# The second layer's projections on rows that are not normed: the root multiplied where accumulators are taken, and the first output gate block ahead of turning the decays

## Chip, cores and metric

One core of one Trainium2 chip runs the whole program. The metric is the device time of an execution in microseconds (us), the median of several runs. Traces come from one profiled execution.

## What is computed

1024 tokens of 1024 features pass three layers: a first block (chunked attention, spatial gating, a gated feed-forward part), a hybrid second block (an mLSTM of four heads beside window attention), and a third (convolution and neighbourhood attention). The change stands at the seam between the first two:

```python
def first_block(...):
    ...
    h = h + (jax.nn.silu(g) * up) @ w_ffn_out[l]
    return rmsnorm(h, norm_final)

def _hybrid_layer(x, p_i, w_in, ...):
    u = x @ w_in
    m_qk, m_v, m_o, m_gates, a_q, a_k, a_v = jnp.split(u, cuts, axis=-1)
    h_m = _mlstm_group(m_qk, m_v, m_o, m_gates, ...)
    h_a = _window_gqa(a_q, a_k, a_v, attn_sink)
    mix = jnp.concatenate([h_m, h_a], axis=-1) @ w_out
    x = _layer_norm(ALPHA * x + mix, ln1_g, ln1_b)
    ...

def _mlstm_group(qk, v, o, gates, ...):
    qk = jax.nn.silu(_centred_dwconv(qk, conv_w, conv_b))
    q, k = jnp.split(qk, 2, axis=-1)
    g = (gates + b_gate)...
    h_fwd = _mlstm_scan(q, k, vh, g[0], jax.nn.log_sigmoid(g[2]))
    h_bwd = flip(_mlstm_scan(flip(q), flip(k), flip(vh), flip(g[1]), flip(jax.nn.log_sigmoid(g[3]))))
    h = h_fwd + h_bwd
    ...
    return (h * norm_g * jax.nn.sigmoid(o.astype(jnp.float32))).astype(v.dtype)
```

The layer's input `x` is `h` with each token's row multiplied by its inverse root mean square (the root) and each feature by its gain `norm_final`. It goes into every projection `x @ w_in`, and, times ALPHA, into the residual.

## The kernel before

Everything is feature-major: `h[128, 8, 1024]` is eight tiles of 128 features by 1024 tokens. A product in fp32 is made of three fp32r products: the operand is split into `x_hi` and `x_lo`, each weight block of 128 output features into `w_hi` and `w_lo`. A feature block (L459, `feature_block`) is 8 tiles x 3 products x 2 halves = 48 matmuls of 128x512 into one of two accumulators, `acc[0]` and `acc[1]`, which alternate turn by turn. A block may begin when the accumulator of the turn before the last is free (`claim` waits on `acc_free`). SyncE loads the raw weight block, POOL splits it (L3162 `w_hi`, L3166 `w_lo`); POOL starts the next split when the first matmul of a block has freed its slot (`w_used`). `feature_pair` (L501) interleaves two blocks tile by tile while the input's tiles are still being made.

The order of each engine is written by hand, one function per engine and stage. At the seam the stages are:

1. `norm_*` with mode "keep" (L639 on). VectorE adds the last feed-forward row to `h` (L762) and sums squares (L779). TensorE multiplies the sums by a matrix of 1/1024 (L580), with small matmuls around it to keep its clock up (L586); ScalarE makes the root (L667, L669). VectorE forms `normed = h * gain * root` (L815), ScalarE `x_hi` (L561) and the new `h` (L752), VectorE `x_lo` (L567).
2. `gates_*`. TensorE multiplies the pair (gate rows, and the query block of head 0), then the key block and the value block, then turns the decays `c_rows` and `m_rows` by matmul (L2221). ScalarE takes the gate rows with their bias (L2237), the query and key blocks into `conv_in` (L2228) and the value block into `vm_t` (L2232), each a copy from the accumulator. VectorE copies the forget rows (L2270), makes log-sigmoids with ScalarE's help (L2239, L2241, L2281), runs four scans (L2286, L2287), forms the decay rows, and convolves query and key (L2342 the first tap, L2345 the other four).
3. `mlstm_*`, once per head. TensorE turns keys and values (L2372, L2377), multiplies the states' products (L2388), the scores (L2396), the output gate block, blocks of the next head and rows of `w_out` for the head before (taken by `add_row`, L1093). VectorE scales keys (`k_decayed`, L2532) and weights (`w_own`, L2539, L2544), decays queries (`q_past`, L2548) and sums the states step by step (`past`, L2560, L2562), convolves the next head's query (L2345), normalises the head's output (L2584 to L2615) and multiplies it by the output gate (`take_mix`, L2512). The products for `past` pass through four PSUM banks in turn. ScalarE loads rows of decays from DRAM (L2351), makes exponentials, SiLU (L2449) and the sigmoid of the output gate straight from its accumulator (L2455), and copies accumulators.
4. `window_*`. Four pairs of attention heads; ScalarE copies each pair's queries from the accumulator, scaled by 0.125 (L2672).

A copy on ScalarE ends by freeing the accumulator (`then_inc(acc_free[s], 1)`); the engines that use the copy wait for that same count.

Of the kernel before, what the change touches and what calls it, by code (L numbers as in the profile page):

```python
# [20 lines left out]
ALU = mybir.AluOpType  # L21
# [61 lines left out]
class Chain:  # L83
# [16 lines left out]
    def reset(self):  # L100
        self.sync()
        if self.n:
# [10 lines left out]
          ("eps6", 1), ("eps5", 1)]  # L113
# [72 lines left out]
def mixer_program(nc, x_t, blocks, n_blocks, params, consts, bias_1, bias_2, bias_3, sgu_rows, sgu_w, p_t,  # L186
                  out_t):

    with ExitStack() as ctx:
# [83 lines left out]
        r_rows = at("r_rows", 182.25, [64, TOK])  # L273
        q_rows = at("q_rows", 186.25, [64, TOK])
        masks = at("masks", 190.5, [P, 2, P])
        head_par = at("head_par", 191.5, [P, HEAD_PAR])
        stats = at("stats", 191.5625, [P, 64])
        head_cols = at("head_cols", 191.8125, [P, M_HEADS, 64])
        own = at("own", 192.8125, [P, 64])
        ends_all = at("ends_all", 193.0625, [P, 2, M_HEADS, 16])  # L280
        norm_gain = at("norm_gain", 193.5625, [P, 1])
        ends = at("ends", 193.625, [64, 16])
        before = at("before", 193.75, [64, TT])
# [9 lines left out]
        past = at("past", 182.25, [P, 2, TT, 132])  # L293
        h_tok = at("h_tok", 124, [P, TT, P])
        mix_t = at("mix_t", 194.25, [P, TOK])
# [6 lines left out]
        local.scores = at("window_scores", 190, [P, 2, 2, 392])  # L302
# [76 lines left out]
        q_exp = sem("q_exp")  # L379
        head_ready, r_out, r_in = sem("head_ready"), sem("r_out"), sem("r_in")  # L380
# [1845 lines left out]
        def conv_input(act, t, part):  # L2226
            s = await_acc(act, t)
            act.activation(conv_in[:, part, 4:TOK + 4], acc[s], ACT.Copy).then_inc(acc_free[s], 1)  # L2228

        def take_value(act, t):  # L2230
            s = await_acc(act, t)
            act.activation(vm_t[:, :], acc[s], ACT.Copy).then_inc(acc_free[s], 1)  # L2232

        def gates_scalar(act, t, ch):
            act.dma_start(masks[:, :, :], consts[:, 2 * P:4 * P].rearrange("p (a b) -> p a b", b=P)).then_inc(mask_in, 16)
            s = await_acc(act, t)
            act.activation(gate_rows[:, :], acc[s], ACT.Identity, bias=col("gate_b")).then_inc(acc_free[s], 1)  # L2237
# [5 lines left out]
            conv_input(act, t, 0)  # L2243
            conv_input(act, t, 1)
            take_value(act, t)
# [3 lines left out]
            act.dma_start(ends_dram, ends[:, :]).then_inc(r_out, 16)  # L2249
            s = await_acc(act, t)  # L2250
# [15 lines left out]
        def gates_vector(dve, t, ch):  # L2266
            s = t.turn % 2
            pass_acc(t)
            dve.wait_ge(acc_free[s], t.count(f"acc{s}"))
            ch.link(dve.tensor_copy(f_rows[:, :], gate_rows[64:128, :]))  # L2270
            ch.link(dve.memset(carry[:, :], 1.0))
            ch.sync()
            ch.link(dve.tensor_scalar(log_f[:, :], f_rows[:, :], -1.0, None, ALU.mult))
            ch.sync()
            dve.tensor_tensor(soft[:, :], f_rows[:, :], log_f[:, :], ALU.max).then_inc(rows_done, 1)
            ch.link(dve.memset(carry[0:32, 0:TOK:P], 0.0))
            ch.link(dve.memset(carry[32:64, P - 1:TOK:P], 0.0))
            ch.link(dve.memset(before[:, :], 0.0))
            dve.wait_ge(soft_ready, t.next("soft_ready"))

# [4 lines left out]
            for at_ in (forward, backward):  # L2285
                ch.link(dve.tensor_tensor_scan(m_rows[at_], log_f[at_], gate_rows[at_], 0.0, ALU.add, ALU.max))  # L2286
                ch.link(dve.tensor_tensor_scan(b_rows[at_], carry[at_], log_f[at_], 0.0, ALU.mult, ALU.add))  # L2287
            ch.sync()
            ch.link(dve.tensor_tensor(r_rows[:, :], b_rows[:, :], m_rows[:, :], ALU.subtract))
            last = (slice(P - 1, TOK, P), slice(0, TOK, P))  # L2290
            for way, rows in enumerate((slice(0, 32), slice(32, 64))):
# [9 lines left out]
                              before[:, :].unsqueeze(2).to_broadcast([64, TT, P]), ALU.add).then_inc(rows_done, 1)  # L2301
            ch.link(dve.memset(conv_in[:, :, 0:4], 0.0))
# [63 lines left out]
        def head_tensor(pe, t, head):  # L2366
# [51 lines left out]
            if head:  # L2418
                mix_rows(pe, t)
                turn_keys_and_values()  # L2420
                feature_block(pe, t)
            else:
                feature_block(pe, t)
                turn_keys_and_values()
# [18 lines left out]
        def head_scalar(act, t, ch, head):  # L2443
# [9 lines left out]
            def output_gate():  # L2453
                s = await_acc(act, t)
                act.activation(o_gate[:, :], acc[s], ACT.Sigmoid).then_inc(acc_free[s], 1)  # L2455

# [14 lines left out]
            if head:  # L2471
                split_mix(act, t)
                take_value(act, t)
# [5 lines left out]
                conv_input(act, t, 0)  # L2479
                pass_acc(t)  # L2480
                output_gate()
            else:
                conv_silu(0, 0)
                output_gate()
# [4 lines left out]
                conv_input(act, t, 0)  # L2489
                take_values()  # L2490
                own_weights()
                pass_acc(t)
            if head < M_HEADS - 1:
                conv_silu(head + 1, 0)
            act.wait_ge(cols_ready, t.next("cols_ready"))
# [5 lines left out]
            conv_input(act, t, 1)  # L2501
# [8 lines left out]
        def take_mix(dve, t):  # L2510
            dve.wait_ge(num_full, t.next("num"))
# [4 lines left out]
        def head_vector(dve, t, ch, head, taken):  # L2516
# [4 lines left out]
            if head:  # L2521
                take_mix(dve, t)
                conv_part(dve, ch, taken, 1)
                pass_acc(t)
# [24 lines left out]
            if not head:  # L2549
                pass_acc(t)  # L2550
            query_taken = pass_input(t)
# [21 lines left out]
            if head:  # L2573
                pass_acc(t)
            key_taken = pass_input(t)
            if head < M_HEADS - 1:
                take_par(dve, ch, t, head + 1)
                conv_part(dve, ch, query_taken, 0)
            for p in range(TT // 2):
# [37 lines left out]
            return key_taken  # L2617
# [47 lines left out]
        def window_scalar(act, t, ch):  # L2665
# [3 lines left out]
            for n in range(HEAD_PAIRS):  # L2669
                act.dma_start(local.bias[:, :, 0:3 * P], bias_2[n]).then_inc(bias_in, 16)  # L2670
                s = await_acc(act, t)
# [903 lines left out]
```

## Time and profile before

| | |
|---|---|
| median of 3 runs | 3369.52 us (3366.59 to 3370.63) |
| profiled execution, first to last instruction (its span; no other time of it is given) | 3365.2 us |
| mean granted TensorE clock | 0.991 of full speed |
| busy: PE, DVE, ACT, POOL | 96%, 58%, 32%, 49% of the span |
| chain that ended last: PE, DVE, ACT | 82%, 10%, 3% |

PE is TensorE's matmuls, DVE VectorE, ACT ScalarE, POOL GpSimd. A row of the timeline gives start, duration, engine, line, operation, tiles written and read, and in brackets how long the engine had been idle before it and what released it. The seam is the stretch from about 1400 us (the last feed-forward row) to 1530 us (head 0's output); the heads 1 to 3 follow to 1743 us, then the window phase.

### The profile page before, as it was taken

What the parts mean: (1) busy time and instruction counts of PE and PEld (TensorE: products, weight loads), DVE (VectorE), ACT (ScalarE), POOL (GpSimd) and SP (SyncE); (2) the same over time, 40 slices, a digit from 0 to 9 for tenths busy, and PEclk for the clock granted to TensorE, in tenths of its full rate; (3) what the DMA queues carried; (4) which work ended last, traced back from release to release, by engine and by line L of the source; (5) the groups of instructions that cost most, each with busy time, mean ns of one, the idle gap of its engine ahead of it and who ended that gap; (6) DMA issues with size and microseconds to landing.
All of it is one profiled execution on the core that took longest, in us unless ns stands there. A gap on an engine that the chain in (4) does not pass through costs nothing.

```text
span 3365.2 us, 41376 instructions
## 1 busy us (share of the span) xinstructions
PE 3227.0 (96%) x15482; PEld 2566.8 (76%) x15482; DVE 1946.2 (58%) x2283; ACT 1080.8 (32%) x1688; POOL 1652.5 (49%) x993
## 2 busy tenths in 40 slices
PE   8999999999999999989999999999999989999997
PEld 6776678768888888777886668888888867777775
DVE  6325546785544444688865664333333468988735
ACT  5435511042222232422224443222222342233352
POOL 5771134437767677332332137667666743333322
PEclk9999999999999999999999999999999999999999
DMA  3231114111211111121211121112111211111111
GB/s 119 106 123 58 41 47 181 44 38 44 63 50 51 49 50 62 38 72 57 88 43 32 40 82 50 51 50 60 43 59 50 77 62 33 49 43 43 49 32 69
DMA packets 59858, 201.41 MB, mean 60 GB/s; under 512 B 6880, under 2 KB 7520, under 8 KB 58720
## 3 DMA queue, kind: packets, MB, share of 16 engines
q1 hardware_dynamic: 45648, 138.43, 12.9%
q10 hardware_dynamic: 14096, 61.39, 4.9%
q8 instruction: 80, 1.31, 0.2%
q14 instruction: 34, 0.28, 0.0%
HBM read 180.39 MB, written 19.40 MB: 59 GB/s over the span
## 4 chain that ended last, share of the span: by engine, by line
PE 82%; DVE 10%; ACT 3%; issue 2%; POOL 2%; DMA 0%; ACTq 0%; DVEq 0%; POOLq 0%
PE acc L1543 27%; PE acc L459 25%; PE acc L1559 14%; PE acc L479 5%; PE acc L501 2%; PE acc L927 2%; PE acc L901 2%; DVE conv_slots L2778 1%; PE acc L551 1%; PE acc L878 1%; ACT band_probs L1042 1%; DVE h L1093 1%; DVE rstd L779 1%; DVE band_scores L997 0%; POOL w_hi L3162 0%
## 5 line engine op out<-in xcount | busy, mean ns | idle before, releaser
L3162 POOL TENSOR_TENSOR w_hi<-raw,zero 128x1024 fp32r<-128x1024 f32 x114 | 233.5, 2049 | 1249.9 <-PE acc L459 584.6
L3177 POOL TENSOR_TENSOR w_lo<-raw,w_hi 128x512 fp32r<-128x512 f32 x318 | 486.9, 1543 | 313.8 <-ACT w_hi L1634 313.4
L1093 DVE TENSOR_TENSOR h<-h,acc 128x1024 f32<-128x1024 f32 x320 | 389.9, 1220 | 277.2 <-PE acc L1559 217.0
L1634 ACT ACTIVATE w_hi<-raw 128x512 fp32r<-128x512 f32 x318 | 193.0, 626 | 552.8 <-POOL raw L3172 169.5
L3166 POOL TENSOR_TENSOR w_lo<-raw,w_hi 128x1024 fp32r<-128x1024 f32 x114 | 323.6, 2839 | 9.0
L1543 PE MATMUL acc<-x_hi,w_hi 128*128 128x512 f32 x812 | 316.3, 390 | 5.3 <-POOL w_lo L3177 2.7
L1543 PE MATMUL acc<-x_hi,w_lo 128*128 128x512 f32 x812 | 315.9, 389 | 0.0
L1543 PE MATMUL acc<-x_lo,w_hi 128*128 128x512 f32 x812 | 315.9, 389 | 0.0
L1874 DVE TENSOR_TENSOR act_g<-high_sum,acc 128x512 f32<-128x512 f32 x53 | 36.5, 688 | 417.1 <-ACT high_sum L1642 417.0
L1543 PE MATMUL acc<-t_hi,w_hi 128*128 128x512 f32 x672 | 262.2, 390 | 2.3 <-ACT snaps L1642 2.3
L459 PE MATMUL acc<-x_hi,w_hi 128*128 128x512 f32 x816 | 255.6, 394 | 6.7 <-POOL w_lo L3166 5.0
L1543 PE MATMUL acc<-t_hi,w_lo 128*128 128x512 f32 x672 | 261.5, 389 | 0.0
L1543 PE MATMUL acc<-t_lo,w_hi 128*128 128x512 f32 x672 | 261.5, 389 | 0.0
L3172 POOL TENSOR_TENSOR raw<-raw 128x512 f32<-128x512 f32 x159 | 234.7, 1476 | 52.1 <-DMA raw<-blocks 42.3
L459 PE MATMUL acc<-x_lo,w_hi 128*128 128x512 f32 x816 | 252.0, 390 | 0.0
L459 PE MATMUL acc<-x_hi,w_lo 128*128 128x512 f32 x816 | 251.9, 390 | 0.0
L2778 DVE SCALAR_TENSOR_TENSOR conv_slots<-conv_slots,par 128x1024 f32<-128x1024 f32 x120 | 227.4, 1895 | 4.1
L1559 PE MATMUL acc<-hid_hi,w_hi 128*128 128x512 f32 x696 | 214.4, 389 | 0.1
L1559 PE MATMUL acc<-hid_hi,w_lo 128*128 128x512 f32 x696 | 214.3, 389 | 0.0
L1559 PE MATMUL acc<-hid_lo,w_hi 128*128 128x512 f32 x696 | 214.2, 389 | 0.0
L459 PEld LDWEIGHTS acc<-x_hi,w_hi 128*128 128x128 f32 x816 | 151.8, 188 | 41.5 <-POOL w_lo L3166 7.4
L1543 PEld LDWEIGHTS acc<-x_hi,w_hi 128*128 128x128 f32 x812 | 152.4, 188 | 38.8 <-issue 3.9
(453 smaller groups left out, 6432.1 us busy)
## 6 DMA issues: line engine op xcount, KB each, us to landing
raw<-blocks SPq DMA_DIRECT2D x211, 512.0 KB, 3.6
raw<-blocks SPq DMA_DIRECT2D x106, 256.0 KB, 2.6
h<-x_t ACTq DMA_DIRECT2D x8, 512.0 KB, 8.5
h<-x_t ACTq DMA_DIRECT2D x2, 2048.0 KB, 13.2
gates_in<-gates_dram ACTq DMA_DIRECT2D x1, 4096.0 KB, 31.9
q_past<-q_dram ACTq DMA_DIRECT2D x8, 512.0 KB, 4.8
w_own<-r_dram ACTq DMA_DIRECT2D x8, 512.0 KB, 6.4
ple_dram<-ple ACTq DMA_DIRECT2D x1, 4096.0 KB, 12.1
```

The costliest lines, as they stand in the source:

```text
L459: ins = pe.matmul(acc[s][:, c], w[:, slot, tile, :], part[:, c], start=(n == 0 and m == 0), stop=(n == last and m == 2))
L479: ins = pe.matmul(acc[s][:, c], w[:, slot, k, :], part[:, k, c], start=(k == 0 and m == 0), stop=(k == KT - 1 and m == 2))
L501: ins = pe.matmul(acc[accs[b]][:, c], w[:, slots[b], k, :], part[:, k, c], start=(k == 0 and m == 0), stop=(k == KT - 1 and m == 2))
L1093: dve.tensor_tensor(h[:, j, :], h[:, j, :], acc[s], ALU.add).then_inc(acc_free[s], 1)
L1543: ins = pe.matmul(bank, half_tile(w, at_, k), part[:, k, :], start=(begins and k == 0 and m == 0), stop=(k == QUARTER - 1 and m == 2), ski ...
L1559: ins = pe.matmul(acc[s][:, c], half_tile(w, (first + half) % 4, 2 * j + n), part[:, c], start=(n == 0 and m == 0), stop=(n == 1 and m == 2))
L1634: act.activation(half_tile_range(w_hi, (2 * p + j) % 4), source.rearrange("p (a b) -> p a b", b=P), ACT.Copy)\
L2778: ins = dve.scalar_tensor_tensor(out=out, in0=shifted, scalar=weight, in1=out, op0=ALU.mult, op1=ALU.add)
L3162: pool.tensor_tensor(hi, raw[:, slot, :], nothing, ALU.add).then_inc(hi_split, 1)
L3166: pool.tensor_tensor(lo, raw[:, slot, :], hi.bitcast(F32), ALU.subtract).then_inc(w_split, 1)
L3172: pool.tensor_tensor(out, in0, in1, op).then_inc(sums_made, 1)
L3177: pool.tensor_tensor(half_tile_range(w_lo, at_), halves(source), half_tile_range(w_hi, at_).bitcast(F32), ALU.subtract).then_inc(half_spli ...
```

## The change

The norm between the two layers is left out as a step of its own. `x_hi` and `x_lo` are split from `h * gain` without the root, and the squares are summed beside the first products, as `raw_norm_*` already does ahead of the feed-forward part of layer 1. The root (`first_root`, one value per token, the same in every partition) is multiplied where an accumulator is taken: the takes of query, key, value, output gate and window queries go from ScalarE's copies to VectorE (`take_scaled`, `take_queries`). `h` itself is scaled by eight VectorE operations at the head of `gates_vector`. The first output gate block is multiplied ahead of the turning of the decays, not behind it, and its sigmoid is done in place on `o_gate`, ahead of the copies of the turned decays. Some buffers get other addresses in SBUF.

```diff
         def gates_tensor(pe, t):
-            feature_pair(pe, t, expect_parts(t, KT), released=True)
-            feature_block(pe, t)
-            feature_block(pe, t)
+            release_next(pe)
+            for _ in range(KT):
+                t.next("squared")
+            feature_pair(pe, t, expect_parts(t, KT), lambda: raw_mean(pe, t), KT - 2, True)
+            for _ in range(3):
+                feature_block(pe, t)
             pe.wait_ge(rows_done, 3)
...
+        def take_scaled(dve, t, out):
+            s = await_acc(dve, t)
+            dve.tensor_tensor(out, acc[s], first_root[:, :], ALU.mult).then_inc(acc_free[s], 1)
+            return acc_free[s], t.count(f"acc{s}")
...
+        def output_gate(act, t):
+            s = t.turn % 2
+            pass_acc(t)
+            act.wait_ge(acc_free[s], t.count(f"acc{s}"))
+            act.activation(o_gate[:, :], o_gate[:, :], ACT.Sigmoid).then_inc(out_gated, 1)
...
         def gates_scalar(act, t, ch):
...
-            act.activation(gate_rows[:, :], acc[s], ACT.Identity, bias=col("gate_b")).then_inc(acc_free[s], 1)
+            act.wait_ge(f_scaled, 1)
+            act.activation(f_rows[:, :], f_rows[:, :], ACT.Identity, bias=col("gate_f")[0:64, :]).then_inc(f_biased, 1)
...
-            conv_input(act, t, 0)
-            conv_input(act, t, 1)
-            take_value(act, t)
+            pass_acc(t, 3)
             act.wait_ge(rows_done, 4)
             act.dma_start(r_dram, r_rows[:, :]).then_inc(r_out, 16)
             act.dma_start(q_dram, q_rows[:, :]).then_inc(r_out, 16)
             act.dma_start(ends_dram, ends[:, :]).then_inc(r_out, 16)
+            output_gate(act, t)
...
         def gates_vector(dve, t, ch):
-            s = t.turn % 2
-            pass_acc(t)
-            dve.wait_ge(acc_free[s], t.count(f"acc{s}"))
-            ch.link(dve.tensor_copy(f_rows[:, :], gate_rows[64:128, :]))
+            for k in range(KT):
+                ch.link(dve.scalar_tensor_tensor(out=h[:, k, :], in0=h[:, k, :], scalar=small[:, 24 + k:25 + k],
+                                                 in1=first_root[:, :], op0=ALU.mult, op1=ALU.mult))
...
+            dve.tensor_tensor(f_rows[:, :], acc[s][64:128, :], first_root[64:128, :], ALU.mult).then_inc(f_scaled, 1)
+            dve.tensor_tensor(gate_rows[0:64, :], acc[s][0:64, :], first_root[0:64, :], ALU.mult).then_inc(acc_free[s], 1)
+            dve.wait_ge(f_biased, 1)
+            dve.scalar_tensor_tensor(out=soft[:, :], in0=f_rows[:, :], scalar=-1.0, in1=f_rows[:, :], op0=ALU.mult,
+                                     op1=ALU.max).then_inc(rows_done, 1)
+            query_taken = take_input(dve, t, 0)
...
             for at_ in (forward, backward):
...
+            key_taken = take_input(dve, t, 1)
...
+            take_scaled(dve, t, vm_t[:, :])
...
-            conv_part(dve, ch, pass_input(t), 0)
-            conv_part(dve, ch, pass_input(t), 1)
-            pass_acc(t)
+            conv_part(dve, ch, query_taken, 0)
+            take_scaled(dve, t, o_gate[:, :])
+            conv_part(dve, ch, key_taken, 1)
...
                 take_mix(dve, t)
                 conv_part(dve, ch, taken, 1)
-                pass_acc(t)
+                take_scaled(dve, t, vm_t[:, :])
                 add_rows(dve, t, ch)
...
-            if not head:
-                pass_acc(t)
-            query_taken = pass_input(t)
+            query_taken = take_input(dve, t, 0)
             for j in range(TT - 1):
...
+            if head:
+                take_scaled(dve, t, o_gate[:, :])
             for p in range(TT // 2):
...
-            return key_taken
+            return take_input(dve, t, 1)
...
-            norm_tensor(pe, t, (16, 34), release=True)
             gates_tensor(pe, t)
...
-            norm_scalar(act, t, ch, "keep", rows=True)
+            raw_norm_scalar(act, t, ch, "norm_final", first_root[:, :], True, ahead=lambda: kept_gain(act, ch))
             gates_scalar(act, t, ch)
...
-            norm_vector(dve, t, ch, "keep", "norm_final", rows=True)
+            raw_norm_vector(dve, t, ch, "norm_final", True)
             gates_vector(dve, t, ch)
```

On VectorE, from the last feed-forward adds (just ahead of the first row) to the query take, the order now is this (`small` holds ALPHA times the gain, L2233 is `take_scaled`, `conv_in` takes the query block):

```order
L2137 SCALAR_TENSOR_TENSOR x_lo<-h,par,x_hi 128x1024 x8
L2147 TENSOR_TENSOR rstd<-raw_squares 128x1024
L2147 TENSOR_TENSOR rstd<-rstd,raw_squares 128x1024 x6
L2286 SCALAR_TENSOR_TENSOR h<-h,small,first_root 128x1024 x8
L2288 MEMSET carry 64x1024
L2290 MEMSET carry 32x8
L2291 MEMSET carry 32x8
L2292 MEMSET before 64x8
L2294 TENSOR_TENSOR f_rows<-acc,first_root 64x1024
L2295 TENSOR_TENSOR gate_rows<-acc,first_root 64x1024
L2297 SCALAR_TENSOR_TENSOR soft<-f_rows 64x1024
L2233 TENSOR_TENSOR conv_in<-acc,first_root 128x1024
```

The products `normed` are gone; the eight scalings of `h` stand between the sums and the first take of the gates' accumulator, and the query take behind `soft`, ahead of `log_f`. The lower parts and sums now come behind all eight adds.

On ScalarE, from the decays' rows to the first SiLU of head 0, the order was this:

```order
L2249 DMA ends_dram<-ends 64x16
L2252 ACTIVATE head_cols<-acc 128x4x16
L2253 ACTIVATE head_cols<-acc 128x4x2x8
L2257 DMA ends_all<-ends_dram 128x64 x2
L2351 DMA q_past<-q_dram 128x1024
L2351 DMA w_own<-r_dram 128x1024
```

and is now this:

```order
L2266 DMA ends_dram<-ends 64x16
L2243 ACT_TABLE_LOAD
L2243 ACTIVATE o_gate<-o_gate 128x1024
L2270 ACTIVATE head_cols<-acc 128x4x16
L2271 ACT_TABLE_LOAD
L2271 ACTIVATE head_cols<-acc 128x4x2x8
L2275 DMA ends_all<-ends_dram 128x64 x2
L2375 DMA q_past<-q_dram 128x1024
L2375 DMA w_own<-r_dram 128x1024
```

The sigmoid of the output gate stood behind the first SiLU and now stands ahead of the copies and the loads.

On VectorE in heads 1 to 3, from the key's convolution (just ahead of the first row) to the sums of states, the order now is:

```order
L2233 TENSOR_TENSOR vm_t<-acc,first_root 128x1024
L1094 TENSOR_TENSOR h<-h,acc 128x1024 x8
L2546 COPY own<-head_cols 128x64
L2550 SCALAR_TENSOR_TENSOR k_decayed<-acc,own 128x1024 x2
L2557 TENSOR_TENSOR w_own<-w_own,own 128x1024 x2
L2562 TENSOR_TENSOR w_own<-w_own,masks 128x1024 x2
L2566 TENSOR_TENSOR q_past<-q_past,conv_out 128x1024 x2
L2233 TENSOR_TENSOR conv_in<-acc,first_root 128x1024
L2576 COPY past<-acc 128x129 x2
L2578 SCALAR_TENSOR_TENSOR past<-past,own,acc 128x129 x12
```

The two rows of L2233 are new on this engine: the value take ahead of the row adds, and the next head's query take ahead of `past`.

## Rows read from the trace of the kernel before

**Rows 1.** Busy time by windows, head 1: us, then each engine, PEclk, DMA, GB/s

```profile
1531.00:1602.00 71.00, 70.72 (x366) 59.09 (x365) 58.54 (x94) 19.06 (x18) 23.24 (x10) 0.98 0.19 61
```

**Rows 2.** Timeline of VectorE, last feed-forward add: start us, us, engine, line

```profile
1401.26 1.21 DVE L762 TENSOR_TENSOR h<-h,acc 128x1024 f32<-128x1024 f32 x1
```

**Rows 3.** Timeline of TensorE, seam

```profile
1442.42 0.73 PE L459 MATMUL acc<-x_hi,w_hi 128*128 128x512 f32 x2 [1.05 <-POOL w_lo L3166]
...
1466.18 0.71 PE L2221 MATMUL acc<-ident,c_rows 64*128 64x64 f32 x8 [1.72 <-DVE m_rows L2297]
...
1489.23 1.04 PE L2372 MATMUL acc<-ident,conv_out 128*128 128x128 f32 x8
...
1529.10 1.97 PE L2362 MATMUL acc<-ident,h_tok 128*128 128x128 f32 x8 [5.23 <-DVE h_tok L2615]
```

**Rows 4.** Timeline of VectorE, seam

```profile
1438.58 1.55 DVE L2270 COPY f_rows<-gate_rows 64x1024 f32<-64x1024 f32 x1 [5.61 <-ACT gate_rows L2237]
...
1446.38 3.09 DVE L2281 SCALAR_TENSOR_TENSOR log_f<-f_rows,soft 64x1024 f32<-64x1024 f32 x1 [1.95 <-ACT soft L2241]
...
1468.29 8.78 DVE L2345 SCALAR_TENSOR_TENSOR conv_out<-conv_in,head_par,conv_out 128x1024 f32<-128x1024 f32 x4
...
1486.46 0.22 DVE L2315 TENSOR_TENSOR head_cols<-head_cols,ends_all 128x64 f32<-128x64 f32 x1
1489.33 0.20 DVE L2528 COPY own<-head_cols 128x64 f32<-128x64 f32 x1 [2.65 <-ACT head_cols L2487]
1490.38 2.36 DVE L2532 SCALAR_TENSOR_TENSOR k_decayed<-acc,own 128x1024 f32<-128x1024 f32 x2 [0.85 <-PE acc L2372]
```

**Rows 5.** Timeline of VectorE, raw norm ahead of layer 1's feed-forward

```profile
717.62 1.22 DVE L1093 TENSOR_TENSOR h<-h,acc 128x1024 f32<-128x1024 f32 x1 [0.35 <-PE acc L459]
718.76 12.61 DVE L2136 SCALAR_TENSOR_TENSOR x_lo<-h,par,x_hi 128x1024 fp32r<-128x1024 f32 x8
...
745.32 1.23 DVE L1952 TENSOR_TENSOR act_g<-acc,rstd 128x1024 f32<-128x1024 f32 x1 [0.25 <-ACT rstd L669]
```

**Rows 6.** Timeline of TensorE, pair beside that raw norm

```profile
721.01 0.93 PE L501 MATMUL acc<-x_hi,w_hi 128*128 128x512 f32 x2 [3.20 <-DVE x_lo L2136]
...
726.98 1.05 PE L501 MATMUL acc<-x_hi,w_hi 128*128 128x512 f32 x2
...
747.88 0.61 PE L501 MATMUL acc<-x_hi,w_lo 128*128 128x512 f32 x2
```

**Rows 7.** Timeline of POOL, split behind that pair

```profile
744.81 2.02 POOL L3162 TENSOR_TENSOR w_hi<-raw,zero 128x1024 fp32r<-128x1024 f32 x1 [21.70 <-PE acc L501]
```

**Rows 8.** Timeline of VectorE, heads 1 and 2, and the first window pair

```profile
1544.68 1.22 DVE L1093 TENSOR_TENSOR h<-h,acc 128x1024 f32<-128x1024 f32 x1 [1.85 <-PE acc L459]
...
1568.76 4.33 DVE L2562 SCALAR_TENSOR_TENSOR past<-past,own,acc 128x129 f32<-128x129 f32 x12
...
1578.20 5.25 DVE L2345 SCALAR_TENSOR_TENSOR conv_out<-conv_in,head_par,conv_out 128x1024 f32<-128x1024 f32 x4
1585.17 0.16 DVE L2584 SCALAR_TENSOR_TENSOR stats<-acc,own 128x4 f32<-128x4 f32 x1 [1.72 <-PE acc L2413]
...
1602.62 1.28 DVE L2512 SCALAR_TENSOR_TENSOR mix_t<-acc,norm_gain,o_gate 128x1024 f32<-128x1024 f32 x1 [1.19 <-PE acc L2362]
...
1614.92 1.22 DVE L1093 TENSOR_TENSOR h<-h,acc 128x1024 f32<-128x1024 f32 x1 [0.65 <-PE acc L459]
...
1756.40 1.22 DVE L1093 TENSOR_TENSOR h<-h,acc 128x1024 f32<-128x1024 f32 x1 [9.05 <-PE acc L459]
```

**Rows 9.** Timeline of POOL, a split beside head 0's first convolution

```profile
1470.09 3.27 POOL L3166 TENSOR_TENSOR w_lo<-raw,w_hi 128x1024 fp32r<-128x1024 f32 x1
```

**Rows 10.** Timeline of ScalarE, seam

```profile
1475.19 0.26 ACT L2262 ACTIVATE head_cols<-ends_all 128x64 f32<-128x64 f32 x1 [5.64 <-DMA ends_all<-ends_dram]
...
1480.93 1.03 ACT L2455 ACTIVATE o_gate<-acc 128x1024 f32<-128x1024 f32 x1
```

**Rows 11.** Timeline of TensorE, states' products of head 1

```profile
1567.47 3.40 PE L2388 MATMUL acc<-v_one,k_decayed 128*128 128x129 f32 x28
```

More of the change, by code:

```diff
@@ L272, in mixer_program @@
         c_rows = at("c_rows", 164.625, [64, TOK])
[L273 to L283, printed above, removed]
+        r_rows = at("r_rows", 180.75, [64, TOK])
+        q_rows = at("q_rows", 184.75, [64, TOK])
+        masks = at("masks", 204, [P, 2, P])
+        head_par = at("head_par", 189, [P, HEAD_PAR])
+        stats = at("stats", 189.0625, [P, 64])
+        head_cols = at("head_cols", 189.3125, [P, M_HEADS, 64])
+        own = at("own", 190.3125, [P, 64])
+        ends_all = at("ends_all", 190.5625, [P, 2, M_HEADS, 16])
+        norm_gain = at("norm_gain", 191.0625, [P, 1])
+        ends = at("ends", 191.125, [64, 16])
+        before = at("before", 191.25, [64, TT])
         conv_out = at("conv_out", 128.5, [P, 2, TOK])
@@ L292, in mixer_program @@
         conv_in = at("conv_in", 168.625, [P, 2, TOK + 8])
-        past = at("past", 182.25, [P, 2, TT, 132])
+        past = at("past", 180.75, [P, 2, TT, 132])
         h_tok = at("h_tok", 124, [P, TT, P])
-        mix_t = at("mix_t", 194.25, [P, TOK])
+        mix_t = at("mix_t", 191.5, [P, TOK])
         mix_hi = at("mix_hi", 176.6875, [P, TOK], F32R)
@@ L2510, in take_mix @@
         def take_mix(dve, t):
+            dve.wait_ge(out_gated, t.next("out_gated"))
             dve.wait_ge(num_full, t.next("num"))
@@ L2578, in head_vector @@
                 conv_part(dve, ch, query_taken, 0)
+            if head:
+                take_scaled(dve, t, o_gate[:, :])
             for p in range(TT // 2):
@@ L2670, in window_scalar @@
                 act.dma_start(local.bias[:, :, 0:3 * P], bias_2[n]).then_inc(bias_in, 16)
-                s = await_acc(act, t)
-                act.activation(local.q_t[:, :], acc[s], ACT.Copy, scale=0.125).then_inc(acc_free[s], 1)
+                taken = pass_input(t)
                 if n == HEAD_PAIRS - 1:
+                    act.wait_ge(*taken)
                     act.dma_start(p_rows[:, :, :], p_t.rearrange("(k p) n -> p k n", p=P)).then_inc(p_in, 16)
@@ L2685, in window_vector, with take_queries @@
         def window_vector(dve, t, ch):
-            pass_acc(t, 2)
+            def take_queries():
+                s = await_acc(dve, t)
+                dve.scalar_tensor_tensor(out=local.q_t[:, :], in0=acc[s], scalar=0.125, in1=first_root[:, :], op0=ALU.mult,
+                                         op1=ALU.mult).then_inc(acc_free[s], 1)
+            pass_acc(t)
+            take_queries()
             add_rows(dve, t, ch)
```

49 lines of the change are left out of this document (21 added, 28 removed).

## The prediction

> **What bounds the kernel now.** I read the page first (shares in the table above), then the busy time by windows, then the timeline of each engine around the seam between layers 1 and 2. In a head of the mLSTM the window row [rows 1] has TensorE busy 70.72 of 71.0 us and VectorE 58.54: whatever delays a matmul there is paid in full, and VectorE has about 12 us of idle time, in small pieces. The seam is different. The last add of a feed-forward row on VectorE [rows 2] starts at 1401.26; the first block after the pair of weight blocks (key of head 0, "k0") starts on TensorE at 1442.42, the transposed keys of head 0 are made at 1489.23, and head 0's output is turned at 1529.10, after 5.23 us of waiting for VectorE [rows 3]. On VectorE the gate rows begin at 1438.58 and `k_decayed` at 1490.38 [rows 4], and there is little idle time between them: the seam up to `k_decayed` is VectorE's, with TensorE less than a microsecond behind (`k_decayed` itself waited 0.85 us for the key transposes).
>
> **The seam without the norm.** The same kernel has this raw form once already, before layer 1's feed-forward, and its rows give the durations. There the last add ends at 718.84, eight lower parts take 12.61 us, and the first operation that uses the root starts at 745.32 [rows 5], 26.5 us after the add. The pair starts at 721.01 and its last matmuls at 747.88, so it ends 29.6 us after the add [rows 6]; POOL begins to split the next block at 744.81 [rows 7]. Here the eight adds no longer share VectorE with sums of squares, so the last one can follow its accumulator and end near 1401.4. Then: POOL's split from 1427.4, root usable at 1427.9, pair finished at 1431.0. Before, k0 began at 1442.42, a microsecond behind its pair, so the pair ends some 10 us earlier. That is what the change gains.
>
> **What takes it back at once.** VectorE now has eight scalings of `h` by the root ahead of the forget rows. They are 128x1024 operations with two SBUF inputs, as the eight lower parts are, and those took 12.61 us beside one POOL split [rows 5]. The bounds are 9.8 us (eight at 1.22, the duration of an add [rows 8]) and 13.3 us (9.8 and the 3.5 that a split costs other such work, below). I take 12.6, the row nearest in form and company: the scalings end at 1440.5. With the memsets (1.1 us) the forget rows start at 1441.7, +3.1 against 1438.58.
>
> That VectorE and POOL hinder each other is in the trace: four convolution taps took 8.78 us [rows 4] while POOL split a block (the second operation, 3.27 us, [rows 9]), and 5.25 us without a split beside them [rows 8], 3.5 us a split. The Trainium skill ("SBUF — State Buffer", section "🔬 SBUF: two separate sides") says that a VectorE operation with two SBUF inputs and a GpSimd operation that reads SBUF exclude each other for the whole instruction. By that rule alone the scalings wait out the whole split, the upper bound of 13.3 us in place of 12.6, and the forecast would be 3379.2. By that rule, too, a take, with one of its inputs an accumulator, never waits for POOL, which no row here shows for a take beside a split. The tap rows agree with the exclusion.
>
> Two takes of the gates' accumulator follow, f rows and gate rows, 1.22 us each (like the add [rows 8], one input an accumulator). It is free at 1444.2, and k0, which claims that accumulator, starts there: 13 us behind the pair, and 1.8 us later than before. After such a wait TensorE starts slowly: the pair of rows 6 began after an idle 3.20 us, its couples of matmuls still took 1.05 us at 726.98 where late ones take 0.61, so some 6.2 us of matmuls ran at half speed, a loss of 3.1 us. From k0 to the key transposes TensorE took 46.8 us, of which 1.72 was a wait for the decays [rows 3]; that wait goes, since the output block now stands ahead of the turning. So on TensorE: 1444.2 + 3.1 + 45.1 = 1492.4, **+3.2**.
>
> **VectorE's way to the same place.** From the forget rows to `log_f` it took 7.8 us (1438.58 to 1446.38 [rows 4]); now it is the f take (1.22), ScalarE's bias, soft (1.2), exponential and logarithm, with ScalarE at 1.03 to 1.1 us each (as its sigmoid [rows 10]) and some 0.1 between: 6.0 us, a gain of 1.8. The query take falls into the wait for ScalarE and costs nothing; were it to run over, log_f would be up to 1.2 later. So log_f stands at +1.3. Key, value and output takes come on top, three of 1.22, since VectorE has no idle time there: +5.0 where the first convolutions end. Behind them VectorE waited 2.65 us for ScalarE's exponential of the decay columns and then 0.85 for the transposes [rows 4]; the first wait stays, the second is covered, so `k_decayed` starts at **+4.1**. This is later than TensorE's +3.2, so it decides: +4. Its bounds: scalings without split waits give +1.3, but TensorE's way then holds it at +0.5; one more split that falls on VectorE's two-input work gives 3.5 more, +7.5.
>
> ScalarE's queue: the sigmoid of the first output gate now stands ahead of the copies of the turned decays, of the two loads of `ends_all` and of four row loads. It waits for the output take, at the end of the first convolution: about 1480.9 (1468.29, its 8.78 us and +3.7). Take, table load and sigmoid end it near 1484.5. The ends took 5.64 us of ScalarE's idle time in all [rows 10], from 1469.5; counted from 1485 this is 1490.7, and VectorE asks for them at about 1491.4. It just fits, and I cost it at nothing.
>
> **The heads.** Head 0: the query take stands before the loop that forms `past`, in a stretch that VectorE sets to 1529.10: **+1.2**. Heads 1 to 3: TensorE makes the states' products in 3.40 us [rows 11], seven steps of 0.49, and may be four steps ahead of VectorE, which needs 0.72 a step from 1568.76 [rows 8]. Before, step 2 was done at 1570.1, before TensorE asked for its bank at 1570.4; with the take in front it is 1571.3: +0.9 a head, **+2.7**. Bounds: 0, and 1.2 a head. The value take now follows the second convolution on VectorE, ahead of the row adds: head 1 has 1.85 us idle there, head 2 only 0.65 [rows 8], head 3 much like it, and the second row claims the accumulator that this take frees: +0.65 twice, **+1.3** (bounds 0 and 2.4). The output and key takes fall into 1.72 and 1.19 us of idle time [rows 8]; without that cover they would cost 1.2 each a head. In the window phase the four query takes lie in idle times of several microseconds, 9.05 at the first [rows 8]: nothing, or 1.2 each if that cover were gone. ScalarE loses its copies, and it was not waited for.
>
> **Sum.** +4.0 + 1.2 + 2.7 + 1.3 = +9.2 us. The profiled execution has a span of 3365.2 us; what lies around it isn't shown, and the median of the runs is 3369.52, 4.3 more. The change moves nothing outside the span, so the forecast is the median with the sum, rounded to +9: **3378.5 us**. All bounds together: +0.5 + 0 + 0 + 0 to +7.5 + 1.2 + 3.6 + 2.4, +0.5 to +14.7.
>
> **Rivals.**
> - *Not slower: the split waits shrink.* Place: the scalings and the convolutions of head 0. Blocks start at other times, so POOL's splits may fall beside takes, which read an accumulator. Without split waits on the scalings `k_decayed` is at about +0.5, and if the query take costs the heads little (+1.2 and +1.3 in all) the end is +3: 3372.5. It decides if the forget rows start before 1439. For: the two splits that cost 3.5 each may move. Against: the k0 split begins 0.5 us ahead of the first scaling.
> - *Faster: the pair's ten microseconds are kept.* Place: k0. If the gates' accumulator is free soon after the pair, all of TensorE's seam moves 10.1 us, and with the heads' takes hidden the end is 3359.4. It decides if k0 starts before 1434. For: TensorE's work in the seam is continuous. Against: eight scalings would have to pass in 4 us, half of their lower bound, or the root come 6 us sooner.
> - *Slower still: ScalarE's queue.* If sigmoid, ends and row loads come late (a margin of under 1 us by the count above), VectorE waits at the decay columns and at `w_own`. Each microsecond is paid to 1529. A landing that is later by the 5.64 us of rows 10 gives +14.8: 3384.3. It decides if VectorE shows an idle time <-DMA or <-ACT of over 3 us in head 0.
> - The change not doing what it says is no case here: the order of both engines shows every moved row.
>
> **Chances.** This kernel's runs tell a difference from none at about 0.2%, 6.7 us: faster is below 3362.8, slower above 3376.3. The forecast has 0.50 (own range 3374 to 3383; a sixth of it within 0.2%), the shrunken waits 0.25 (same), the ten microseconds kept 0.10 (faster), the late queue 0.15 (slower). So faster 0.10, same 0.33, slower 0.57. The range leaves out the faster case and the far tail: 3366 to 3386.
>
> **What would show it.** Right: k0 idle some 13 us behind the pair, ended by VectorE's gate take; forget rows at +3; `k_decayed` at +4; the states' products longer by 0.9 in heads 1 to 3; the first row add's idle time gone in heads 2 and 3. Wrong: scalings in under 10 us, k0 before 1440, or a seam that ends on ScalarE's loads.

## The result, and the profile after

The changed kernel took 3379.95 us (median of 6 runs, 3379.02 to 3384.12), the kernel before 3369.57 (3366.19 to 3370.63): ratio 1.0036, 95% interval 1.0026 to 1.0047. It is slower by 10.4 us by the medians and by 12.1 by the ratio; the forecast was 3378.5, +9.

The two profiled executions must not be compared by their spans (3365.2 and 3382.4). The changed kernel's is its longest run: 3384.12 us for a span of 3382.4, so 1.7 us lie around a span, and with the same 1.7 the profiled execution of before would stand near 3366.9, below its median (the forecast had put all 4.3 us between span and median around the span). So I count every stage from the last feed-forward part: the matmul of L487 (L488 now) that follows the last matmul of L1559, which is in neither change. TensorE's timeline of before, and then of the changed kernel:

```profile
1399.99 0.39 PE L487 MATMUL acc<-ident,mean_w 128*128 128x128 f32 x2
```

```profile
1401.65 0.39 PE L488 MATMUL acc<-ident,mean_w 128*128 128x128 f32 x2
...
1446.80 1.19 PE L460 MATMUL acc<-x_hi,w_hi 128*128 128x512 f32 x2 [13.87 <-DVE gate_rows L2295]
...
1481.29 0.70 PE L2225 MATMUL acc<-ident,c_rows 64*128 64x64 f32 x8
...
1493.73 1.04 PE L2396 MATMUL acc<-ident,conv_out 128*128 128x128 f32 x8
...
1536.36 1.97 PE L2386 MATMUL acc<-ident,h_tok 128*128 128x128 f32 x8 [5.24 <-DVE h_tok L2630]
```

TensorE's key block k0 now starts after 13.87 us of waiting for the take of the gate rows; the turning of the decays waits for nothing any more (before 1.72, [rows 3]), and the wait for head 0's output is as long as it was. VectorE's timeline of the changed kernel, the answers to [rows 2] and [rows 4]:

```profile
1401.85 1.22 DVE L1094 TENSOR_TENSOR h<-h,acc 128x1024 f32<-128x1024 f32 x1 [1.51 <-PE acc L1560]
...
1429.77 12.94 DVE L2286 SCALAR_TENSOR_TENSOR h<-h,small,first_root 128x1024 f32<-128x1024 f32 x8 [5.08 <-ACT first_root L670]
...
1444.18 1.23 DVE L2294 TENSOR_TENSOR f_rows<-acc,first_root 64x1024 f32<-64x1024 f32 x1
...
1450.05 3.09 DVE L2303 SCALAR_TENSOR_TENSOR log_f<-f_rows,soft 64x1024 f32<-64x1024 f32 x1 [1.08 <-ACT soft L2260]
...
1475.74 5.25 DVE L2369 SCALAR_TENSOR_TENSOR conv_out<-conv_in,head_par,conv_out 128x1024 f32<-128x1024 f32 x4
...
1483.31 8.79 DVE L2369 SCALAR_TENSOR_TENSOR conv_out<-conv_in,head_par,conv_out 128x1024 f32<-128x1024 f32 x4
1492.02 0.22 DVE L2339 TENSOR_TENSOR head_cols<-head_cols,ends_all 128x64 f32<-128x64 f32 x1
1494.89 0.20 DVE L2546 COPY own<-head_cols 128x64 f32<-128x64 f32 x1 [2.65 <-ACT head_cols L2503]
1495.12 2.36 DVE L2550 SCALAR_TENSOR_TENSOR k_decayed<-acc,own 128x1024 f32<-128x1024 f32 x2
...
1512.23 2.36 DVE L2586 SCALAR_TENSOR_TENSOR w_own<-acc,w_own 128x1024 f32<-128x1024 f32 x2 [1.83 <-issue]
```

`k_decayed` no longer waits for the key transposes, which end 0.35 us ahead of it: VectorE's chain, with the 2.65 us for ScalarE's exponential in it, sets it. By stages, in us from the reference matmul:

| stage | before | changed | difference | forecast |
|---|---|---|---|---|
| forget rows begin (VectorE) | 38.59 | 42.53 | +3.9 | +3.1 |
| k0 begins (TensorE) | 42.43 | 45.15 | +2.7 | +1.8 |
| `log_f` | 46.39 | 48.40 | +2.0 | +1.3 |
| decay columns of head 0 | 86.47 | 90.37 | +3.9 | +5.0 |
| `k_decayed` of head 0 | 90.39 | 93.47 | +3.1 | +4.1 |
| head 0 turned | 129.11 | 134.71 | +5.6 | +5.2 |
| head 1 turned | 201.50 | 209.01 | +7.5 | +6.1 |
| head 2 turned | 271.84 | 281.03 | +9.2 | +7.7 |
| head 3 turned | 342.10 | 353.25 | +11.2 | +9.2 |
| first scores of the window phase | 368.03 | 379.34 | +11.3 | +9.2 |
| norm behind the window phase | 547.93 | 560.04 | +12.1 | +9.2 |

The last row is this matmul of TensorE, before and then in the changed kernel:

```profile
1947.92 1.98 PE L580 MATMUL acc<-rstd,mean_w 128*128 128x512 f32 x4 [1.24 <-DVE rstd L779]
```

```profile
1961.69 1.98 PE L581 MATMUL acc<-rstd,mean_w 128*128 128x512 f32 x4 [1.26 <-DVE rstd L780]
```

The seam with head 0 loses 5.6 us, the heads 1 to 3 another 5.6. The window phase, forecast at nothing, adds 0.8, in the first three of its four pairs (0.2, 0.2 and 0.4); which wait that is remains open. In the heads, on TensorE's timeline of the changed kernel (the states' products of head 1, and the second row of `w_out` in heads 2 and 3):

```profile
1577.82 2.21 PE L2412 MATMUL acc<-v_one,k_decayed 128*128 128x129 f32 x12 [0.26 <-DVE past L2576]
...
1624.64 0.73 PE L460 MATMUL acc<-mix_hi,w_hi 128*128 128x512 f32 x2 [0.58 <-DVE vm_t L2233]
...
1696.75 0.73 PE L460 MATMUL acc<-mix_hi,w_hi 128*128 128x512 f32 x2 [0.67 <-DVE vm_t L2233]
```

The products that ran through in 3.40 us [rows 11] now stop for VectorE's `past`, and the second row of `w_out` stops for the value take. These are the two waits of the forecast, at the two places.

ScalarE's queue, which I had costed at nothing, did fit (its timeline):

```profile
1482.65 1.06 ACT L2243 ACTIVATE o_gate<-o_gate 128x1024 f32<-128x1024 f32 x1 [8.67 <-DVE o_gate L2233]
...
1486.09 0.26 ACT L2280 ACTIVATE head_cols<-ends_all 128x64 f32<-128x64 f32 x1 [0.73 <-DMA ends_all<-ends_dram]
```

The sigmoid held the queue for 8.67 us, and the ends were still there 5.9 us before VectorE asked for them at 1492.02. The 5.64 us of [rows 10] were not a price of the loads alone: they held the wait for the ends' write to DRAM too. Now that write (issued at 1472.03) had landed while the sigmoid waited, the loads went out at 1482.66, and 3.4 us later the ends were there.

### The profile page after: what moved, and what is told of

The parts are those of the page before. It is cut to its first block, busy times and chain, and to the rows that moved or that the text cites. A ratio compares the mean times of both kernels' runs of the same rounds, so it can differ in the third digit from the quotient of the medians.

```text
span 3382.4 us, 41117 instructions
## 1 busy us (share of the span) xinstructions
PE 3228.5 (95%) x15382; PEld 2564.1 (76%) x15382; DVE 1970.7 (58%) x2305; ACT 1056.3 (31%) x1664; POOL 1652.0 (49%) x993
## 4 chain that ended last, share of the span: by engine, by line
PE 80%; DVE 12%; ACT 3%; issue 3%; POOL 2%; DMA 0%; ACTq 0%; DVEq 0%; POOLq 0%
PE acc L1544 26%; PE acc L460 23%; PE acc L1560 14%; PE acc L480 4%; PE acc L502 2%; PE acc L928 2%; PE acc L902 2%; DVE conv_slots L2799 1%; PE acc L552 1%; PE acc L879 1%; DVE h L1094 1%; POOL w_lo L3198 1%; ACT band_probs L1043 1%; DVE conv_out L2369 1%; POOL raw L3193 1%
## 5 line engine op out<-in xcount | busy, mean ns | idle before, releaser
L1094 DVE TENSOR_TENSOR h<-h,acc 128x1024 f32<-128x1024 f32 x328 | 399.7, 1220 | 269.3 <-PE acc L1560 226.6
L460 PE MATMUL acc<-x_hi,w_hi 128*128 128x512 f32 x816 | 256.8, 396 | 19.7 <-DVE gate_rows L2295 13.9
```

What stands on the lines that cost most here:

```text
L460: ins = pe.matmul(acc[s][:, c], w[:, slot, tile, :], part[:, c], start=(n == 0 and m == 0), stop=(n == last and m == 2))
L1094: dve.tensor_tensor(h[:, j, :], h[:, j, :], acc[s], ALU.add).then_inc(acc_free[s], 1)
```

## Experiments

Two theories stood after the result. A: the seam is the sum of VectorE's work from the root to `k_decayed`, and the scalings of `h` are the largest new piece of it; in the heads, the query take costs because it stands ahead of `past`. B: the price in the seam is TensorE's 13.9 us of waiting. All runs below count stages from the same reference matmul. The first four share the runs of the kernel before (3368.15 us median), the last two others (3368.59).

**The takes first (e1_takes_first).** The scalings move behind the value take:

```diff
         def gates_vector(dve, t, ch):
-            for k in range(KT):
-                ch.link(dve.scalar_tensor_tensor(out=h[:, k, :], ...
...
             take_scaled(dve, t, vm_t[:, :])
+            for k in range(KT):
+                ch.link(dve.scalar_tensor_tensor(out=h[:, k, :], ...
```

> The eight scalings of h move from ahead of the forget rows to behind the value take, just ahead of head 0's first convolution; nothing is left out. Theory A (the sum of VectorE's work from the root to k_decayed sets the seam): TensorE's key block starts at about 1434 instead of 1446.8, yet k_decayed stays within -2 to +1 us of the changed kernel, and the time is 3377 to 3381. Theory B (the price is TensorE's 13.9 us wait for the gates' accumulator and the slow clock behind it): k_decayed 8 to 12 us earlier, 3368 to 3372.

Measured: 3378.50 us, ratio to before 1.0032 (1.0019 to 1.0044). TensorE's timeline, then VectorE's:

```profile
1431.41 0.70 PE L460 MATMUL acc<-x_hi,w_hi 128*128 128x512 f32 x2 [1.01 <-DVE gate_rows L2292]
...
1476.28 1.19 PE L460 MATMUL acc<-x_hi,w_hi 128*128 128x512 f32 x2 [10.84 <-DVE o_gate L2233]
...
1490.06 1.04 PE L2396 MATMUL acc<-ident,conv_out 128*128 128x128 f32 x8
```

```profile
1458.15 10.65 DVE L2324 SCALAR_TENSOR_TENSOR h<-h,small,first_root 128x1024 f32<-128x1024 f32 x8
...
1491.21 2.35 DVE L2550 SCALAR_TENSOR_TENSOR k_decayed<-acc,own 128x1024 f32<-128x1024 f32 x2 [2.64 <-PE acc L2396]
```

k0 now begins 31.5 us after the reference, 13.6 earlier than in the changed kernel: the pair's gain is there. But behind three blocks and the turning TensorE waits 10.84 us for VectorE's output take, which stands behind the scalings and the query's convolution. `k_decayed` comes only 2.1 us earlier, just outside theory A's -2. The last to come are here the key transposes (`k_decayed` waits 2.64 us for them): the output block behind the long wait took 13.78 us at a mean granted clock of 0.79, against 10.97 at 1.00 in the changed kernel. Theory B falls: the wait only moves.

**No scalings (e2_no_scalings).** The loop of the eight scalings is deleted.

> Leaves out the eight scalings of h, so the residual of layer 2 lacks its root and gain. Theory A: VectorE's 12.9 us go from the seam, TensorE's way (key block near 1434, four blocks and the turning, 45 us) then ends close behind, k_decayed 11 to 13 us earlier; 3367 to 3370, about the time before. Theory C (the scalings are mostly covered by TensorE's pair and the cost lies in the takes of the heads): at most 4 us less, 3376 or more.

Measured: 3366.69 us, ratio to before 1.0000 (0.9991 to 1.0009). TensorE's timeline and VectorE's:

```profile
1429.59 0.70 PE L460 MATMUL acc<-x_hi,w_hi 128*128 128x512 f32 x2 [0.97 <-DVE gate_rows L2292]
```

```profile
1478.69 2.35 DVE L2547 SCALAR_TENSOR_TENSOR k_decayed<-acc,own 128x1024 f32<-128x1024 f32 x2 [1.45 <-PE acc L2393]
```

`k_decayed` stands at 80.6 us from the reference: 12.8 earlier than in the changed kernel (the scalings took 12.94), and 9.8 earlier than before. That is the gain that the change makes and gives back. In this run TensorE comes last: VectorE's decay columns are 14.2 us earlier than in the changed kernel, and `k_decayed` then waits 1.45 us for the transposes. Theory A holds in the seam (its range of times, 3367 to 3370, was missed by 0.3 us), C falls. The window phase begins at 365.6, only 2.4 before the kernel before, since the heads keep their new waits, and the norm behind it begins level with the kernel before (547.8 and 547.9).

**The output block behind the turning (e3_output_after).** The second part of the change is undone, on all three engines:

```diff
-            for _ in range(3):
+            for _ in range(2):
                 feature_block(pe, t)
...
             take_turn(pe, t)
+            feature_block(pe, t)
```

> Puts the first output gate block back behind the turning of the decays and its sigmoid back behind the first SiLU; the raw norm stays. Theory A: the decays are ready at 1469.6 and the value block ends at about 1470.7, so the turning waits for nothing and the output block ends 1.3 us later, VectorE's output take with it: +1, 3380 to 3382.5. Theory D (the sigmoid in front of the copies and row loads on ScalarE is a cost): 2 to 4 us less, 3376 to 3378.

Measured: 3380.52 us, ratio to before 1.0038 (1.0024 to 1.0051). TensorE's timeline and VectorE's:

```profile
1468.29 0.71 PE L2225 MATMUL acc<-ident,c_rows 64*128 64x64 f32 x8
```

```profile
1481.25 1.22 DVE L2234 TENSOR_TENSOR o_gate<-acc,first_root 128x1024 f32<-128x1024 f32 x1 [1.60 <-PE acc L460]
```

The turning waits for nothing either way, VectorE waits 1.60 us for the later output block (0.40 in the changed kernel), `k_decayed` comes 1.0 us later, and the window phase begins at 379.4 against 379.3. So this part of the change is worth 1.0 us at `k_decayed`, as theory A said, and nothing that shows at the end. Head 0 gave 0.7 of it back: its scores took 2.71 us here and 3.40 in the changed kernel, at different granted clocks (more on that under e4). The gain of 2 to 4 us that theory D expected from the sigmoid's old place did not come; since block and sigmoid were moved back together, a smaller one can't be told apart.

**The query take inside the loop (e4_take_in_loop).**

```diff
-            query_taken = take_input(dve, t, 0)
             for j in range(TT - 1):
...
                 ch.sync()
+                if j == 2:
+                    query_taken = take_input(dve, t, 0)
```

> The query take of each head moves from ahead of the loop that forms past to behind its third step. Theory A (TensorE's states' products wait for VectorE's banks because of this take): the products of heads 1 to 3 fall from about 4.3 to 3.4 us, head 0 is unchanged, -3, 3376 to 3378. Rival: the take is paid wherever it stands, no change, 3379 to 3381.

Measured: 3376.45 us, ratio to before 1.0028 (1.0016 to 1.0039). TensorE's timeline in head 1, and VectorE's in head 0:

```profile
1569.40 3.40 PE L2412 MATMUL acc<-v_one,k_decayed 128*128 128x129 f32 x28
```

```profile
1506.61 2.35 DVE L2587 SCALAR_TENSOR_TENSOR w_own<-acc,w_own 128x1024 f32<-128x1024 f32 x2
```

The products are back at 3.40 us in one piece, and heads 1 to 3 are shorter by 1.6, 0.9 and 1.0 us. What I had not expected: head 0 gains too. From `k_decayed` to the turned head it takes 39.0 us, against 41.2 in the changed kernel and 38.7 before. In the changed kernel VectorE stood idle for 1.83 us ahead of this `w_own` (row 1512.23 above), waiting for the scores that TensorE makes behind the products (they end at 1512.13); here there is no such wait. TensorE's scores of head 0 before, in the changed kernel and in e4:

```profile
1502.87 2.00 PE L2396 MATMUL acc<-conv_out 128*128 128x128 f32 x16
```

```profile
1508.73 3.40 PE L2420 MATMUL acc<-conv_out 128*128 128x128 f32 x16
```

```profile
1504.10 2.32 PE L2420 MATMUL acc<-conv_out 128*128 128x128 f32 x16
```

So the gain has two parts. The scores begin 12.5 us behind `k_decayed` before and in e4, and 13.6 in the changed kernel: these 1.1 us are the take. And they took 2.00 us at a mean granted clock of 0.98 before, 3.40 at 0.55 in the changed kernel and 2.32 at 0.84 in e4: the other 1.1 us are TensorE's clock. The clock is no fixed price of the take: in e1, e2 and e3, where the take stands as in the changed kernel, the scores began 13.6 us behind `k_decayed` too, and took 2.55, 3.53 and 2.71 us.

The window phase begins at 373.5, 5.9 us earlier. The ratios to before, 1.0028 against 1.0036, show about half of it (2.7 us); their intervals are about as wide as that.

**A version that keeps the gain (e5_spread), and its bound (e6_none_in_loop).** Rows 0 to 2 of `h` are scaled by VectorE in the wait behind the decay columns, rows 3 to 7 by ScalarE (gain) and POOL (root), the large memset moves ahead of the root, and the query take stands in the loop:

```diff
+            for k in range(H_ON_VECTOR, KT):
+                act.activation(h[:, k, :], h[:, k, :], ACT.Copy, scale=small[:, 24 + k:25 + k]).then_inc(h_gained, 1)
...
                               ends_all[:, :, :, 0:8].rearrange("p w h n -> p h w n"), ALU.add).then_inc(cols_made, 1)
+            for k in range(H_ON_VECTOR):
+                ch.link(dve.scalar_tensor_tensor(out=h[:, k, :], ...
...
-            split_blocks(BEHIND_1 + 2, MIXED_2, PLAIN_2, 2)
+            split_blocks(BEHIND_1 + 2, PLAIN_2 + 46, PLAIN_2, 2)
+            pool.wait_ge(conv_summed, 3)
+            for k in range(H_ON_VECTOR, KT):
+                pool.wait_ge(h_gained, k - H_ON_VECTOR + 1)
+                pool.tensor_tensor(h[:, k, :], h[:, k, :], first_root[:, :], ALU.mult).then_inc(h_scaled, 1)
+            split_blocks(PLAIN_2 + 46, MIXED_2, PLAIN_2, 2)
```

> A version meant to keep what the change gains: rows 0 to 2 of h are scaled by VectorE right behind the decay columns, where it waits 2.65 us for ScalarE and then for the key transposes; rows 3 to 7 get their gain from ScalarE in its idle stretch before the root and their root from POOL behind head 0's loop of states; the large memset moves ahead of the root; the query take stands behind the third step of past. Theory A (VectorE's work in the seam and the query take are the whole cost): as without scalings (365.6 us from the last feed-forward matmul to the window phase, against 368.0 before and 379.3 in the changed kernel), less 5 for the take and 1 for the memset, 359 to 361 there and a time 6 to 9 us below the kernel before. Rival (the scalings are paid again where they go, by POOL's lock against VectorE or by late weight splits): 363 us or more there, and no difference from before that the runs can tell.

> The same without any scaling of h (left out: the residual of layer 2 lacks root and gain), so that the difference to the run beside it is the price that the spread scalings still have. Theory A: 359 to 360.5 us from the last feed-forward matmul to the window phase, within 1 us of the spread version. Rival: 2 us or more below it.

Measured: e5 3363.82 us, ratio to before 0.9989 (0.9980 to 0.9998), e6 3364.44 us, 0.9986 (0.9977 to 0.9995). VectorE's timeline of e5, then POOL's:

```profile
1474.23 3.68 DVE L2348 SCALAR_TENSOR_TENSOR h<-h,small,first_root 128x1024 f32<-128x1024 f32 x3
1477.82 0.19 DVE L2558 COPY own<-head_cols 128x64 f32<-128x64 f32 x1
1478.62 2.36 DVE L2562 SCALAR_TENSOR_TENSOR k_decayed<-acc,own 128x1024 f32<-128x1024 f32 x2 [0.60 <-PE acc L2405]
...
1515.49 1.85 DVE L2641 TENSOR_TENSOR h_tok<-h_tok,stats 128x1024 f32<-128x1024 f32 x1
```

```profile
1504.61 11.65 POOL L3293 TENSOR_TENSOR h<-h,first_root 128x1024 f32<-128x1024 f32 x5 [6.18 <-DVE conv_out L2378]
```

The same window phase begins at 361.5 in e5 and at 360.0 in e6. So e5 is 1.6 us behind. Some 0.9 of it are the scalings: the three took 3.68 us in a wait of 2.65, so that `own`, ahead of `k_decayed`, comes 0.25 us later from the reference, and head 0's normalisation on VectorE took 1.85 us where 1.17 is usual, beside POOL. Most of the rest is TensorE's clock: the output block took 12.62 us at a mean granted clock of 0.86 in e5 and 11.01 at 1.00 in e6, so `k_decayed` waits 0.60 us for the transposes. No scaling is needed for that: in e2 the block took 12.60 us at 0.87. e5 is 4.8 us faster than the kernel before by the medians and 3.7 by the ratio, whose interval only just leaves out no difference; I had expected 6 to 9 and 359 to 361. Part of what is missing goes in the window phase: its first scores come 6.5 us ahead of the kernel before, the norm behind it only 4.4 (543.5 from the reference). In all six experiments this phase took 181.8 to 182.2 us, against 179.9 before and 180.7 in the changed kernel; why is open.

## Why the prediction was right

- **Bound of the seam.** VectorE sets it: shown by e2, where 12.94 us of VectorE's work were worth 12.8 at `k_decayed`, and by e1, where TensorE started 13.6 us earlier, waited for VectorE further on, and 2.1 us were left. TensorE's own way to the transposes came to +2.8, forecast +3.2: k0 began 0.9 later than forecast, but the slow matmuls behind its wait cost some 1.7 us and not 3.1 (the first four couples took 3.54 us, later ones 0.45 each).
- **The raw norm's times.** The first operation on the root came 26.7 us after the last add (1429.77 after 1403.07; taken from [rows 5]: 26.5). The memsets took 1.5 us with their gaps, not 1.1, so the forget rows stood at +3.9 and not at +3.1.
- **The scalings.** 12.94 us, forecast 12.6 between 9.8 and 13.3. POOL's split stood where it was forecast (its timeline):

```profile
1429.25 1.90 POOL L3183 TENSOR_TENSOR w_hi<-raw,zero 128x1024 fp32r<-128x1024 f32 x1 [21.94 <-PE acc L502]
1431.22 3.22 POOL L3187 TENSOR_TENSOR w_lo<-raw,w_hi 128x1024 fp32r<-128x1024 f32 x1
```

  Between the value that I took and the one that the Trainium skill's exclusion gives ("SBUF — State Buffer", section "🔬 SBUF: two separate sides"), the measured one lies in the middle; with e1's 10.65 us for the same eight, beside the last 1.2 us of a split, it is plain that the company decides.
- **VectorE's way to `k_decayed`.** Forecast +4.1, measured +3.1. The term that was mis-sized is the waits for POOL, which I had left as they were. From `log_f` to the decay columns VectorE took 42.0 us against 40.1: +1.9, where three takes should have added 3.7. The four taps of the query took 5.25 us in place of 8.78, since no split fell beside them, and the second pair of scans 4.5 in place of 8.5. Against that, `ends` took 2.55 us in place of 0.35 and the query's first tap 2.97 in place of 0.75, both beside a split. VectorE's timeline before, then in the changed kernel:

```profile
1453.99 4.03 DVE L2286 TENSOR_TENSOR_SCAN m_rows<-log_f,gate_rows 32x1024 f32<-32x1024 f32 x1
1457.95 4.42 DVE L2287 TENSOR_TENSOR_SCAN b_rows<-carry,log_f 32x1024 f32<-32x1024 f32 x1
```

```profile
1457.66 2.28 DVE L2308 TENSOR_TENSOR_SCAN m_rows<-log_f,gate_rows 32x1024 f32<-32x1024 f32 x1
1459.87 2.25 DVE L2309 TENSOR_TENSOR_SCAN b_rows<-carry,log_f 32x1024 f32<-32x1024 f32 x1
...
1464.83 2.55 DVE L2315 TENSOR_TENSOR ends<-b_rows,m_rows 32x8 f32<-32x8 f32 x2
```

  Where the splits would fall had not been worked out ahead, so the microsecond won here is luck.
- **The query take.** In heads 1 to 3 the products did lose 0.9 to 1.0 us each (from 3.25 to 4.25 between their start and the scores in head 1; forecast 0.9). In head 0 the take cost 1.1 us (the scores begin 13.6 and not 12.5 us behind `k_decayed`; forecast 1.2); e4 shows both. But from `k_decayed` to the turned head it is +2.5: the other 1.4 us are the scores themselves, 3.40 us in place of 2.00 at a lower granted clock, for which VectorE waits. The sum had no term for that, and that it is the change that causes it is not shown.
- **The value take.** 0.58 and 0.67 us in heads 2 and 3, forecast 0.65 each.
- **Head 1.** +1.9, forecast +0.9. The rest is mostly TensorE's clock behind the 5.24 us wait: couples of matmuls still took 1.05 us at 1541.55, 3.6 us behind the first of the block at 1537.98, where before 1532.58, 1.9 us behind 1530.72, was the last slow one; the seventh couple starts 0.7 us later behind the first than before. That it is the change that causes this is not shown: in e2, whose heads are those of the changed kernel, head 1 took only 0.9 more than before (73.27 against 72.39). All six runs of the changed kernel had a mean granted clock of 0.986 to 0.989, those of the kernel before 0.989 to 0.993; what that costs in all is not isolated by any run.
- **Rivals.** "The split waits shrink" came true in its mechanism, at the query's taps and the second pair of scans, but for a microsecond at `k_decayed` and not before the forget rows, its deciding point. "The ten microseconds are kept" did not come, though e2 shows that they were there to be kept: without scalings `k_decayed` was 9.8 us earlier than before. The late queue of ScalarE did not come: in head 0 VectorE waited for ScalarE at most the 2.65 us that were there before, and for no DMA.

The total is then +5.6 in the seam and head 0 (forecast 5.2), +5.6 in the heads 1 to 3 (4.0), +0.2 up to the window phase and +0.8 in it (0): 12.1 between these two executions, forecast 9.2, and 10.4 by the medians. The mechanism was the forecast one, at the forecast places, but the good fit of the seam is in part luck: `k_decayed` came a microsecond earlier than forecast and the rest of head 0 took 1.3 more, for reasons that have nothing to do with each other. Of the 2.9 us that the sum lacked, 1.4 are the slow scores of head 0, some 0.7 the slow matmuls of head 1 and 0.8 the window phase.

## What to carry to other kernels

When a norm is moved behind the products, count the multiplications that move with it and ask which engine they land on and ahead of which wait: here ten microseconds won on TensorE met thirteen of new work on the engine that already set the stretch. An operation that nobody needs soon (the scaled residual) should not stand ahead of one that frees an accumulator, but moving it within the same engine's busy stretch only moves the wait; it has to go into idle time or to another engine. A take that is put ahead of a loop which feeds another engine delays that engine by about its own length (0.9 to 1.1 us here for a take of 1.22), and whatever waits for that engine with it.

## What the runs showed of the hardware

POOL's split slowed an operation of VectorE with only one SBUF input. In the changed kernel's VectorE timeline the value take, which reads an accumulator, and POOL's first operation are both untouched beside each other (1.21 and 1.89 us), while the first tap behind it, one input of 128x1024, took 2.97 us in place of 0.75 (row 1482.53 of the same kernel: 0.74) beside the second:

```profile
1470.75 1.21 DVE L2233 TENSOR_TENSOR vm_t<-acc,first_root 128x1024 f32<-128x1024 f32 x1
...
1472.74 2.97 DVE L2366 TENSOR_SCALAR conv_out<-conv_in,head_par 128x1024 f32<-128x1024 f32 x1
...
1482.53 0.74 DVE L2366 TENSOR_SCALAR conv_out<-conv_in,head_par 128x1024 f32<-128x1024 f32 x1
```

```profile
1470.79 1.89 POOL L3183 TENSOR_TENSOR w_hi<-raw,zero 128x1024 fp32r<-128x1024 f32 x1 [3.63 <-PE acc L460]
1472.76 2.40 POOL L3187 TENSOR_TENSOR w_lo<-raw,w_hi 128x1024 fp32r<-128x1024 f32 x1
```

The tap ended 0.55 us behind the end of POOL's operation (1475.71 and 1475.16), about its own 0.75. The section of the Trainium skill named above says that an operation in a two-port mode excludes POOL too; that this tap runs in one is not shown by any row.

Either engine can be the one that waits. Before, POOL's operation and a scan of VectorE (two SBUF inputs) start together at 1453.99: POOL's takes 1.89 us, the scan 4.03 (shown above). In the changed kernel POOL's starts 0.12 us behind the scan of 1459.87: the scan takes 2.25 us, POOL's 3.83. POOL's timeline before, then in the changed kernel:

```profile
1453.99 1.89 POOL L3162 TENSOR_TENSOR w_hi<-raw,zero 128x1024 fp32r<-128x1024 f32 x1 [5.60 <-PE acc L459]
```

```profile
1459.99 3.83 POOL L3183 TENSOR_TENSOR w_hi<-raw,zero 128x1024 fp32r<-128x1024 f32 x1 [7.93 <-PE acc L460]
```
